# Chunk modulation sums on VectorE, gate copies one slot earlier, modulation units moved out of the short heads

## The edit

1. **Sums on DVE.** ACT's accumulating activations are gone. In `shift_and_scale` DVE sums the transposed `acc0` out of PSUM in one `reduce_sum` (768 or 1024 numbers on each partition). One semaphore replaces two.
2. **Order on DVE at the turns of chunks 1, 2 and 3.** `split_lo(w+3)`, which is the remainder of the next chunk's first slot, now stands ahead of the sum instead of behind h's remainder; in chunks 2 and 3 an `a_unit` also stands between the two.
3. **Order on ACT.** In iteration w of the gate stage ACT copies out the gate sum of w, not of w-1, ahead of `split_hi(w+3)`.
4. **The beginning.** PE turns x's last two pairs ahead of the first sums instead of behind them, ACT reads them there, and the filler matmul `spare` moves from the first turn to just before slot 0.
5. **Units.** Slots 35, 36, 37 and 42 take one more unit each (12 become 16), heads 0 and 1 one less at steps 6 and 11 (18 become 16 each). From head 2 on the numbering is as before.

```diff
@@ -130,11 +130,12 @@
     def last_in_slot(u):
         return max((v for v in range(u) if unit_slot(v) == unit_slot(u)), default=-1)
 
-    UNITS_3 = {W_LOW + j: n for j, n in enumerate((0, 1, 1, 1, 2, 2, 2, 2, 1))}
+    UNITS_3 = {W_LOW + j: n for j, n in enumerate((0, 2, 2, 2, 2, 2, 2, 2, 2))}
     UNITS_H = [2, 1, 1, 1, 1, 1, 1, 2, 2, 2, 2, 2]
+    UNITS_E = [2, 1, 1, 1, 1, 1, 0, 2, 2, 2, 2, 1]
     UNITS_L = [2, 1, 1, 1, 1, 1, 1, 2, 2, 1, 0, 0]
     UNITS_M = [1, 1, 2, 1, 0, 2, 0, 2, 1, 2, 0, 2, 1, 1, 0, 1]
-    assert sum(UNITS_3.values()) + (HEADS - 1) * sum(UNITS_H) + sum(UNITS_L) + sum(UNITS_M) == 6 * KT
+    assert sum(UNITS_3.values()) + EARLY * sum(UNITS_E) + (HEADS - 1 - EARLY) * sum(UNITS_H) + sum(UNITS_L) + sum(UNITS_M) == 6 * KT
 
 
 
@@ -272,7 +273,7 @@
             "unit_done ada_used acc_zero mod_done mods_ready part_read")
         unit_half, mod_half, first_hi, unit_used = sems("unit_half mod_half first_hi unit_used")
         first_ready, first_h32, first_h = sems("first_ready first_h32 first_h")
-        shift_turned, sum_read = sems("shift_turned sum_read")
+        sum_read, = sems("sum_read")
         scol_ready, xsq, xsqrt, xn_ready, colsT, cols_read = sems("scol_ready xsq xsqrt xn_ready colsT cols_read")
         xt_done, xt_read, h_act, h_dve, h_hi, h_ready = sems("xt_done xt_read h_act h_dve h_hi h_ready")
         x2t_done = sems("x2t_even x2t_odd")
@@ -594,16 +595,11 @@
                 act.activation(xT[:, 2 * b:2 * b + 2, TOK:TOK + P], two[:, :, 0:P], ACT.Copy)
                 act.activation(xT[:, 2 * b:2 * b + 2, TOK + P:], two[:, :, P:2 * P][:, :, ::-1], ACT.Copy).then_inc(xt_read, 1)
 
-            for b in range(6):
+            for b in range(8):
                 x_out(b)
 
             def h_part(q):
                 act.wait_ge(xt_read, 8)
-                for m, turned, n in ((0, shift_turned, q), (1, mod_done, q + 1)):
-                    act.wait_ge(turned, n)
-                    for j in range(CHUNK[q]):
-                        part, col = ps[:, 6 + m, P * j:P * (j + 1)], KT * m + K0[q] + j
-                        act.activation(part, part, ACT.Identity, accum_out=modsf[:, col:col + 1]).then_inc(sum_read, 1)
                 act.wait_ge(mods_ready, q + 1)
                 act.wait_ge(h_ready, 2 * q)
                 for j in range(2):
@@ -631,8 +627,6 @@
             act.wait_ge(arr[0], fills(0))
             act.activation(hi[:, 0, 1024:slot_elements(0)], raw[:, 0, 1024:slot_elements(0)], ACT.Copy).then_inc(hi_done, 1)
             split_hi(1)
-            x_out(6)
-            x_out(7)
             split_hi(2)
 
             def gate_out(w):
@@ -653,7 +647,9 @@
                     act.activation(gate_banks(q, s), gate_sum(q, s), ACT.Copy).then_inc(gate_seed, 1)
 
             for w in range(W_HEAD):
-                if w:
+                if w < W_LOW:
+                    gate_out(w)
+                elif w > W_LOW:
                     gate_out(w - 1)
                 gate_in_again(w + 2)
                 q, s = gate_at(w)
@@ -1009,7 +1005,10 @@
 
             def shift_and_scale(q):
                 qs = slice(K0[q], K0[q + 1])
-                dve.wait_ge(sum_read, 2 * (K0[q + 1] - K0[1]))
+                dve.wait_ge(mod_done, q + 1)
+                dve.reduce_sum(mods[:, M_SH1:M_SC1 + 1, qs], ps[:, 6:8, 0:P * CHUNK[q]].rearrange("p m (j n) -> p m j n", n=P),
+                               AX.X).then_inc(sum_read, 1)
+                dve.wait_ge(sum_read, q)
                 link(dve.tensor_tensor(mods[:, M_SH1:M_SC1 + 1, qs], mods[:, M_SH1:M_SC1 + 1, qs],
                                        cols[:, 0:2 * KT].rearrange("p (m k) -> p m k", m=2)[:, :, qs], ALU.add))
                 dve.scalar_tensor_tensor(mods[:, M_SC1, qs], mods[:, M_SC1, qs], 1.0, cols[:, COL_PRE1 + K0[q]:COL_PRE1 + K0[q + 1]],
@@ -1125,7 +1124,10 @@
                     dve.wait_ge(low_x, 2)
                     link(dve.tensor_tensor(galow[0:RANK, :], ps[0:RANK, 7, 0:TOK], galow_x[0:RANK, :], ALU.add))
                     dve.tensor_tensor(galow[0:RANK, :], galow[0:RANK, :], galow_lo[0:RANK, :], ALU.add).then_inc(low_ready, 1)
-                if kind == GATE and q < NQ - 1 and s == (6 if q == NQ - 2 else 5):
+                turn = kind == GATE and q < NQ - 1 and s == (6 if q == NQ - 2 else 5)
+                if turn:
+                    if q < NQ - 2:
+                        split_lo(w + 3)
                     if 0 < q < NQ - 2:
                         a_unit()
                     shift_and_scale(q + 1)
@@ -1135,7 +1137,8 @@
                     h_lo(q + 1)
                 for _k in range(2 if kind == VALUE else (2, 2, 2, 2, 4 if q else 3, 0, 0 if q else 1, 2)[s] if kind == GATE else 0):
                     a_unit()
-                split_lo(w + 3)
+                if not turn or q == NQ - 2:
+                    split_lo(w + 3)
                 if w == W_LOW:
                     dve.wait_ge(pool_step, 24)
                     dve.tensor_copy(mask8[:, 0, :], maskf[:, 0, :])
@@ -1275,7 +1278,7 @@
                     if n == HEAD_N - 1:
                         dve.wait_ge(root_done, I + 1)
                         dve.reciprocal(stat[:, 14:16], stat[:, 12:14]).then_inc(rr_ready, 1)
-                    for k in range(UNITS_H[n] if I < HEADS - 1 else UNITS_L[n]):
+                    for k in range((UNITS_E if I < EARLY else UNITS_H if I < HEADS - 1 else UNITS_L)[n]):
                         ada_unit()
 
             def merged(cb):
@@ -1627,7 +1630,7 @@
             turn_x(0)
             turn_x(1)
             pe.wait_ge(xn_ready, 2 * TT)
-            for b in range(2, 6):
+            for b in range(2, 8):
                 turn_x(b)
             pe.wait_ge(cols_read, 2)
             pe.wait_ge(unit_in[PE_UNIT % 8], 32)
@@ -1642,19 +1645,19 @@
             def next_sums(q):
                 pe.wait_ge(unit_done, units_through(KT * q + KT - 1))
                 if q > 1:
-                    pe.wait_ge(sum_read, 2 * (K0[q] - K0[1]))
+                    pe.wait_ge(sum_read, q - 1)
                     pe.wait_ge(value_copy, min(q - 1, EARLY))
                 for m in range(2):
                     for j in range(CHUNK[q]):
                         ins = pe.transpose(ps[:, 6 + m, P * j:P * (j + 1)], acc0[:, q % 2, m, P * j:P * (j + 1)], ident[:, :])
-                    ins.then_inc(mod_done if m else shift_turned, 1)
+                ins.then_inc(mod_done, 1)
 
             pe.wait_ge(unit_half, 1)
             unit_sums(0, acc0[:, 0, :, :], ones[:, 0:1], False).then_inc(mod_half, 1)
             pe.wait_ge(unit_done, units_through(KT - 1))
             unit_sums(1, acc0[:, 0, :, :], ones[:, 0:1], False).then_inc(mod_done, 1)
-            turn_x(6)
-            turn_x(7)
+            pe.wait_ge(xt_read, 4)
+            spare(1)
 
             def first_slot():
                 bank = 2 * GATE_PAIR[0][0]
@@ -1694,12 +1697,12 @@
                     first_slot().then_inc(used, 1)
                     continue
                 if kind == VALUE:
-                    pe.wait_ge(sum_read, 2 * (K0[q + 1] - K0[1]))
+                    pe.wait_ge(sum_read, q)
                     pe.wait_ge(hi_done, w + 1)
                     tokens_still(w % 4, hT, 0, 6, True, True, w + 1).then_inc(used, 1)
                     continue
                 if w == W_LOW:
-                    pe.wait_ge(sum_read, 2 * (KT - K0[1]))
+                    pe.wait_ge(sum_read, NQ - 1)
                     pe.wait_ge(hi_done, w + 1)
                     pe.wait_ge(lo_done, w + 1)
                     for k in range(KT):
@@ -1729,9 +1732,6 @@
                 tokens_still(w % 4, hT, K0[q], 2 * GATE_PAIR[q][s], fresh, True, w + 1,
                              h_hi_is_ready if by_parts else None, CHUNK[q], gate_open(q, s), h_lo_is_ready).then_inc(used, 1)
                 if q < NQ - 1 and s == 6:
-                    if q == 0:
-                        pe.wait_ge(unit_done, units_through(2 * KT - 2))
-                        spare(1)
                     next_sums(q + 1)
                 if w == W_LOW + 2:
                     pe.wait_ge(low_ready, 1)
```

## What the kernel has to compute

```
mod = silu(c) @ w_ada + b_ada                  # 2048 -> 6*2048: sh1, sc1, gt1, sh2, sc2, gt2
h = rmsnorm(x, g_pre_mix) * (1 + sc1) + sh1
proj = h @ w_in                                # GLA q,k,v,gate, a rank-16 factor, MoBA q,k,v, gate_a, gate_b
y_a, y_b = gla(...) @ w_gla_out, moba(...) @ w_moba_out
y = (sigmoid(gate_a) * y_a + sigmoid(gate_b) * y_b) @ w_o
x = x + gt1 * rmsnorm(y, g_post_mix)
x = x + gt2 * rmsnorm(conv_ffn(rmsnorm(x, g_pre_ffn) * (1 + sc2) + sh2), g_post_ffn)
```

## The kernel as it stood

| | |
|---|---|
| median of three runs | 1457.69 us (1457.59 to 1458.81) |
| the profiled execution | 1461.54 us, span 1459.8 us |
| PE busy | 1425.0 us (98%) |
| DVE busy | 1085.7 us (74%) |
| ACT busy | 763.8 us (52%) |
| DMA moved | 367.08 MB, mean 251 GB/s |

### One profiled run, no edit

How to read it: one execution, slowest core, us unless ns; L and a number is a source line. 1 busy time by engine, 2 the same in 40 slices (tenths; PEclk the granted TensorE clock), 3 DMA queues, 4 the chain that set the end, 5 groups by cost and what they waited for, 6 DMA issues and landing times.

```text
span 1459.8 us, 19896 instructions
## 1 busy us (share of the span) xinstructions
PE 1425.0 (98%) x7296; PEld 1215.6 (83%) x7296; DVE 1085.7 (74%) x1159; ACT 763.8 (52%) x921; POOL 84.2 (6%) x165
## 2 busy tenths in 40 slices
PE   4999999999999999999999999999999999999998
PEld 4787778888888888878888888888888888888886
DVE  6888879997979878855778787787777766545545
ACT  6566773454545465343854554554455455443443
POOL 2000001111111100000000000000000000000000
PEclk9999999999999999999999999999999999999999
DMA  9999979998978877848477776677675655555653
GB/s 353 379 352 371 340 263 342 305 327 290 316 259 293 268 251 255 289 171 317 139 248 234 243 238 222 207 239 242 219 243 180 195 178 196 195 190 190 201 188 129
DMA packets 240570, 367.08 MB, mean 251 GB/s; under 512 B 12015, under 2 KB 178673, under 8 KB 239746
## 3 DMA queue, kind: packets, MB, share of 16 engines
q1 hardware_dynamic: 220576, 294.69, 61.3%
q0 software_dynamic: 18848, 69.23, 13.0%
q10 hardware_dynamic: 1090, 2.40, 0.4%
HBM read 364.18 MB, written 2.10 MB: 251 GB/s over the span
## 4 chain that ended last, share of the span: by engine, by line
PE 87%; DMA 6%; DVE 3%; ACT 3%; issue 1%; SPq 0%; DVEq 0%; ACTq 0%
PE ps L1540 86%; DMA raw<-in_w_in 3%; DMA raw<-in_w_up 1%; DMA adar<-in_w_ada 1%; ACT hi L560 1%; DMA xn<-in_x 1%; DMA raw<-in_w_moba_out 1%; DVE acc L985 1%; DVE lo L975 1%; ACT ps L606 0%; DVE yt L1360 0%; ACT junk L578 0%; DVE x L1363 0%; ACT hi L918 0%; PE ps L1848 0%
## 5 line engine op out<-in xcount | busy, mean ns | idle before, releaser
L1540 PE MATMUL ps<-hT,hi 128*128 128x512 f32 x1936 | 466.7, 393 | 1.6 <-ACT hi L918 0.8
L1540 PEld LDWEIGHTS ps<-hT,hi 128*128 128x128 f32 x1936 | 356.7, 189 | 72.9 <-DVE hT L1385 1.1
L560 ACT ACTIVATE hi<-raw 128x2048 fp32r<-128x2048 f32 (+1 forms) x123 | 222.3, 1808 | 242.6 <-DMA raw<-in_w_in 158.1
L975 DVE TENSOR_TENSOR lo<-raw,hi 128x2048 fp32r<-128x2048 f32 (+1 forms) x123 | 264.5, 2153 | 80.6 <-ACT hi L560 80.4
L1540 PEld LDWEIGHTS ps<-hT,lo 128*128 128x128 f32 x1920 | 246.1, 191 | 9.8 <-DVE lo L975 0.5
L1540 PE MATMUL ps<-hT,lo 128*128 128x256 f32 x1920 | 249.2, 283 | 0.1
L1488 DVE TENSOR_TENSOR lo<-raw,hi 128x2048 fp32r<-128x2048 f32 x88 | 199.0, 2290 | 35.9 <-ACT hi L918 35.8
L1540 PE MATMUL ps<-hi,hT 128*128 128x512 f32 x768 | 187.6, 395 | 2.1 <-ACT hT L615 1.2
L1540 PE MATMUL ps<-hi,asp 128*128 128x512 f32 x704 | 175.8, 389 | 0.0
L918 ACT ACTIVATE hi<-raw 128x2048 fp32r<-128x2048 f32 x88 | 165.5, 1905 | 12.0 <-DMA raw<-in_w_up 11.0
L1540 PEld LDWEIGHTS ps<-hi,hT 128*128 128x128 f32 x768 | 142.6, 189 | 34.1 <-issue 2.1
(11 more groups left out here) (266 smaller groups left out, 1326.5 us busy)
## 6 DMA issues: line engine op xcount, KB each, us to landing
raw<-in_w_up SPq DMA_DIRECT2D x176, 512.0 KB, 4.5
raw<-in_w_in SPq DMA_DIRECT2D x146, 512.0 KB, 5.9
ada<-in_w_ada POOLq DMA_DIRECT2D x128, 512.0 KB, 5.3
raw<-in_w_down SPq DMA_DIRECT2D x88, 512.0 KB, 4.2
adar<-in_w_ada SPq DMA_DIRECT2D x64, 384.0 KB, 8.1
raw<-in_w_o SPq DMA_DIRECT2D x32, 512.0 KB, 4.8
adar<-in_w_ada SPq DMA_DIRECT2D x16, 512.0 KB, 9.0
raw<-in_w_gla_out SPq DMA_DIRECT2D x16, 512.0 KB, 4.8
```

The source lines that it names most:

```text
L560: act.activation(hi[:, w % 4, 0:n], raw[:, w % 4, 0:n], ACT.Copy).then_inc(hi_done, 1)
L975: dve.tensor_tensor(lo[:, w % 4, 0:n], raw[:, w % 4, 0:n], hi[:, w % 4, 0:n].bitcast(F32), ALU.subtract).then_inc(lo_done, 1)
L1540: return pe.matmul(out_, lhsT, rhs, start=start, stop=stop, skip_group_check=open_sum)
```

## A guess before measuring

PE, busy 98% of the span, was taken to bound the kernel, so only its waits count. Turns 2.2, slot 43 5.8 and head 1 -3.7 gave +4.3 on the median 1457.69: 1462.0 us, range 1455.5 to 1467.5.

## Timing with the edit

Run time stayed within half a per cent, up by 0.36%.

The changed kernel takes 1463.26 us (median of 8 runs, 1462.19 to 1465.45) against 1458.57 for the kernel before beside it: ratio 1.0036, 95% interval 1.0025 to 1.0047, some 5 us slower. The profiled execution of after is a typical run (1463.26, span 1461.5). That of before lies 3 us above its median, so two profiles side by side show only 1.7 of the 5 us. A second profile of before (first experiment, 1457.09) is the better partner, and I use both.

The account below looks back on a forecast made before the run.

Parts of the forecast that it names:

- Slot 43, +5.8: Last chunk: PE waits 4.1 us at the median for DVE's addition, plus 1.7 for the clock; ends 2.4 and 7.4.
- L - 1.2: PE's wait before slot 43, L being the landing time of unit 8's load: 2.4, 4.1 or 5.7 us.
- hides in that slower stretch: DVE's extra unit behind slot 42, 1.3 us, was said to be hidden in the slower stretch after slot 43's wait.
- what decides is unit 8: Before slot 43: unit 8, loadable only after `tri_done`, now stands ahead of slot 40's addition on DVE and delays it.
- The turns, +2.2: Turns of chunks 1 to 3: 1.0 us later at chunk 3, plus 1.7 for the clock, less 0.5 won back.
- a landing that does not move, because the DMA engines are full: Turn of chunk 3: the next first slot's bytes still land at 144.43, so the new serial chain starts no earlier.
- rival "faster": Transfers follow PE; turns gain 4.7 us, total 1451.7 or 1453.4; decided by chunk 3's landing over 2 us earlier; chance 0.14.
- My +1.0 for chunk 3: First slot of chunk 3: PE starts at 152.2 and ends at 156.4, 1.0 us later than before.
- The clock at a turn: Chunk 3: PE's idle time becomes one piece of 2.9 us, after which a slower clock costs 1.7 us.
- The beginning, 0: Start of the kernel: a microsecond either way is lost or won before the first turn, so nothing.
- Head 1, -3.7: Heads 0 and 1: the renumbered units remove head 1's stall, 1.98 us of wait plus 1.7 of clock; ends -3.7 and 0.
- only one unit meets that transfer: Head 1: units 39, 40 and 41 go out up to two steps earlier, leaving one beside the weights' transfer, not three.

Follow-up runs that it names:

- e0: The kernel before, unchanged, profiled once more (the first experiment): 1457.09 us, one run.
- e1: The kernel after with the two unit tables of the kernel before: median 1460.28 us, ratio to before 1.0014.
- e4: The kernel after with 20 products of no use on PE ahead of its wait before slot 43: 1464.24 us, ratio to before 1.0040.
- e3: The kernel after with THREE_FROM 10 in place of 8, so units 8 and 9 use the two areas of units 0 to 7: 1463.79 us.
- e2: The kernel before with the new unit tables alone: 1463.36 us, ratio to before 1.0032.
- e12: e3 without the loads of units 2 to 9, DVE working them on old data: 1459.97 us, ratio to before 1.0003.
- e5: e1 with the next slot's remainder put back behind the remainder of h: 1457.12 us, ratio to before 0.9993.
- e7: e1 with 6 products of no use on PE at the start of chunks 1 to 3, ahead of the wait for h: 1457.65 us.
- e8: e1 with DVE's turn reordered: sum and scaling of h, next slot's remainder, remainder of h, then units: 1457.08 us, ratio to before 0.9989.
- e11: The kernel before with only the beginning of the kernel after (x transposes and filler `spare`): 1459.33 us, ratio to before 1.0002.
- e9: e8 with two units behind slots 35 and 36, third area from unit 10, lighter table in head 1 alone: 1453.36 us, ratio to before 0.9964.

## Looking back

### Why the prediction was right, and where it wasn't

**The total** was right: +4.3 on the median, 4.7 measured, 1463.26 against 1462.0 and slower by more than 0.2%. That it came so close is in part luck, for the terms don't add up to it as they stand. In the pair that the working was read from, before and after, the stretch up to the low slot gives -0.25 where 2.2 was forecast, slot 43 +7.2 (5.8), head 1 -3.9 (-3.7) and the rest -1.4 (0), 1.7 in all. Against e0 the same four are +0.6, +7.5, -1.8 and -0.2, 6.1 in all. The difference of the medians, 4.7, lies between, since before's ordinary runs carry on the mean 1.5 us that e0 lacks (1458.57 against 1457.09) and lack 3.0 of what its first profile carries. So slot 43 was set 1.4 to 1.7 too low, the turns 0.3 (by e1's median) to 2.5 too high, head 1 took off up to 1.9 too much, and two steps of the reasoning fell.

**Slot 43, +5.8.** The place, the addition it waits for, DVE idle for a unit and the clock behind it are all there. The formula L - 1.2 gives 4.6 for the L of that run (loaded at 225.87, landed 5.8 later); 4.98 was measured, and the load went out 0.55 behind slot 41's first matmul (225.32), where the formula begins. As a term it was mis-sized: +7.2 (low to t0, 93.34 against 86.10). The clock was charged 1.7; it made the first products 2.3 slower, but e4 shows that this cost nothing. What by the prediction "hides in that slower stretch", the unit behind slot 42, is what comes next, as e4 and e12 show. And the step "what decides is unit 8" failed: e3 freed unit 8 and lost as much, e2 lost it at unit 7, and e12 shows that it is the supply through two areas as a whole. Of the extra units in slots 35 to 37 the prediction said that two fall into waits and the third costs 1.3; it had no wait for their loads. DVE's remainder of slot 42, before and after:

```profile
223.46 2.28 DVE L975 TENSOR_TENSOR lo<-raw,hi 128x2048 fp32r<-128x2048 f32 x1
...
226.69 2.28 DVE L971 TENSOR_TENSOR lo<-raw,hi 128x2048 fp32r<-128x2048 f32 x1
```

It comes 3.2 us later, before unit 8 has cost anything.

**The turns, +2.2.** The size is near e1's 1.9 in the medians, and two of its reasons hold: the remainder in front makes the chain longer (e5), and the clock falls behind one long wait (e7). The step that failed is "a landing that does not move, because the DMA engines are full". It came 2.2 earlier, over the 2 us by which the prediction itself would know its rival. SP's queue had the reason already in the profile before:

```profile
SPq L369 <- PE ps L1540: 1085.8, 245, 18.9
```

SP waits for PE to free a slot, 1086 us and 245 times (57.6 us and 22 times of it between 60 and 160 us). In after SP issued the loads ahead of chunk 3 some 1.2 us earlier (131.10 against 132.33), as PE was; where the other 1.0 of the 2.2 comes from no run shows. A share of 1.05 tells that the engines are busy while a transfer is on, not that the next one couldn't come earlier. In e8, with PE 3 us faster through the stage, the bytes of chunk 3's first slot came 3.6 earlier (ACT rounds them at 140.85). Only behind that is the reading right: landings every 4.7 us then hold PE for 1.8 us. So the rival "faster" had the mechanism of chunk 3's start (transfers follow PE), and the order of DVE's turn kept it from happening; but e8, which has the better order, is about 1.6 us faster than before, not 4.7. My +1.0 for chunk 3 was no delay at all: PE starts at 149.95 in both profiles.

**The clock at a turn** I charged once for certain. In the five profiles that have after's turns (after, e1, e3, e4, e12) eleven waits at turns last 1.5 to 2.3 us; five are followed by slow products (after, e3 and e12 at chunk 3; e4 and e12 at chunk 1), six by none. From T0 to low it is 122.38 with no fall (e1), 123.0 to 124.5 with one, 125.16 with two (e12). So I should have charged it as a chance; what decides between the two no run shows. The Trainium skill, page "TensorE: Matmul & The Clock Gate", section "HAM oscillation — how this bites in real kernels", tells of the clock falling at each of a loop's waits for transfers; here the waits are for ACT's rounding, and five of the eleven agree.

**The beginning, 0**: right in the sum (e11). But the 0.8 to 1.0 us are still there at the first turn and are given back behind it, where I had them lost before it.

**Head 1, -3.7.** In the profiled pair -3.87, against e0 -1.80, against the mean of the nine profiles -2.8: for ordinary runs the term was some 1 to 2 too large, because the clock doesn't fall behind that stall in every run. The stall goes in after, e2, e3 and e4, but not in e12, which has the same tables and no wait before slot 43. POOL, the chain (start, us, what) and PE there:

```profile
353.77 0.53 POOL L548 DMA_DIRECT2D ada<-in_w_ada  x1 [5.38 <-DVE acc_a L1002]
...
354.16 9.90 DMA raw<-in_w_in
...
367.27 2.29 PE L1545 MATMUL ps<-mqk 128*128 128x128 f32 x8 [1.91 <-ACT ps L740]
```

Here one unit goes out beside the slot's transfer, not three, and the transfer takes 9.90 us as it did beside three before (9.98). So the step "only one unit meets that transfer" would not have been enough. The four kernels also have a wait of 4 to 5 us before slot 43 (in e4 filled with products), which can shift PE against the loads; in e9, without that wait, the lighter table cleared head 1 and a stall of 1.40 came up in head 0. So whether the table or the wait relieved head 1 in after stays open. The Trainium skill, page "DMA: Bandwidth & Descriptors", section "Queues, rings and completion order", has each DMA engine alternate between queues with work. By the prediction's reading of it a meeting of units and weights only moves to another place; e9's stall in head 0 agrees with that, but that the alternation is the reason no run shows.

**Signs**: one wait for h at each turn, none for `lo`, none before slot 6 of 0.75, reductions of 0.95 (three) and 1.22 (one), as stated. The wait of chunk 3 was 1.87, under the 2 to 3 given. None of the signs of being wrong came: chunk 3's first slot ends at some 155.7 (154.36 and the last six of its matmuls), unit 8 is late, and PE waits nowhere in heads 0 and 1.

### What to carry to other kernels

Work that is moved to an idle stretch of an engine brings its loads along: before adding a step to a slot, divide the landing plus the use by the number of buffers, and compare it with the time that the consumer leaves for one piece (here 3.1 to 3.9 us against 2.8). Where several small steps release another engine, put the ones that engine waits for first, and what it needs a microsecond later behind them: e8 has the work of e1 in another order and is 3 us faster. And before costing an edit against a stall, ask what part of it is a chance: of the 3.7 us that I meant to save, the clock's 1.7 came in four profiles of nine.

### What the runs showed of the hardware

A wait of TensorE of about 2 us drops the clock to 0.50 in some places and runs and not in others, with the same work around it: 2.24 us at chunk 1 in after (no fall) and 2.28 in e4 (six products in 2.90 us):

```profile
69.35 2.90 PE L1543 MATMUL ps<-hi,hT 128*128 128x512 f32 x6 [2.28 <-ACT hT L611]
```

The stretch behind it (69.5 to 72.0) has a granted clock of 0.50, that of after (67 to 72) 1.00. Six products of no use in such a wait took 2.6 us off the median (e7). And a 512 KB load of a unit lands in 3.6 to 6.9 us within one stage, so what depends on one landing has a spread of 3 us before anything is changed.
